# Operand offsets of the matmuls: moving operands and ring slots at 64 modulo 256, weights of the Strassen products at 128

## The chip, the cores and the metric
The kernel runs on one core of a Trainium2 chip, as one program. The metric is the device time of one execution in microseconds; three runs of the kernel before gave 3319.55 us as their median (3316.45 to 3319.96). A core has TensorE (PE, matrix products, with the loading of weights shown as PEld), VectorE (DVE), ScalarE (ACT), GpSimd (POOL) and SyncE (SP, which here only issues DMAs). Operands of PE lie in SBUF: 128 partitions, in each of them a stretch of bytes in which every tensor has an offset. Results go to PSUM, in this kernel eight banks named PA to PD, two each.

## What is computed
Four transformer layers at 512 tokens of width 1024, all in float32. The first two layers are: FFN, mixer (stick-breaking attention, latent attention, gated convolution, output projection), FFN, and a gated embedding. The last two are a mixer (sparse attention with an index, then dilated attention, each with attention to 256 memory tokens) and an FFN. Each step begins with an RMS norm and ends in a residual sum. What this document is about is mostly the six FFNs, in the reference

```python
def swiglu(x, w_gate, w_up, w_down):
    return (jax.nn.silu(x @ w_gate) * (x @ w_up)) @ w_down
```

with `w_gate` and `w_up` 1024 x 2816 and `w_down` 2816 x 1024.

## The kernel before
Activations are held transposed: a tile such as `X` is 128 partitions x 8 chunks x 512 tokens, and a chunk is the moving operand of a matmul. A float32 product is made of three matmuls in the one-pass type `fp32r`: every operand is split into a high part, rounded to `fp32r`, and the low rest, and PE adds high weights x high operand, low weights x high operand, high weights x low operand. `HH` and `HL` are high and low part of the normed input, `HIDH` and `HIDL` those of the FFN's hidden layer, `NH` and `NL` those of the memory tokens.

Weights come as pieces of 512 KB, that is 128 x 1024 floats or eight tiles of 128 x 128. A piece lands in a slot of 8 KB a partition. `slot_at` lists the slots' offsets: 0 to 3 are the ring, 4 to 10 lie inside other regions that are free at the time. Three tensors lie on each slot: `raw` (as landed, 4 KB), `WL` (the low part, on top of `raw`) and `WH` (the high part, the second 4 KB). SP issues the loads, POOL or ACT makes `WH`, POOL or DVE makes `WL`, and PE waits for a semaphore ahead of each piece. In a plain piece (`piece`, L754 to L756; `chunk_high` and `chunk_low`, L762 to L766) each of eight weight tiles meets a moving operand of 512 columns.

In an FFN, the 22 blocks of hidden units are 4 plain ones and 9 pairs. A pair is computed by a Strassen-like scheme with seven products in place of eight (`pair`, `product`, L904 to L906). A product is one slot of weights, 8 tiles, with three matmuls of 256 columns each: 24 matmuls. Products 0, 3 and 5 have a half of `HH`/`HL` as moving operand, products 1, 2, 4 and 6 a sum of token halves, `TH`/`TL` (from `TF`, four of each, made once in an FFN by DVE and ACT and placed at `sum_at`). `PART_SLOTS` says which slot holds the weights of which product. The weights of a product are loaded (SP, L552), summed where the scheme wants it (POOL, L663 to L674, and one adding DMA, L656), then split: the high part by ACT (L1702), the low part by DVE (`low`, L2247). Order on each engine is fixed by the program; products run in the order 0 to 6, and PE waits ahead of each for `part_lo` (the low part of its weights) and ahead of some for `seeded` or `left_read`, with which ACT (L1742) and DVE hand it a prepared PSUM bank. Then follows the down projection over `HIDH`/`HIDL` with ring slots; where the next step works by token halves its last chunk is done in 256-column matmuls (`half_piece`, L1021 to L1023).

All offsets are given out one after the other by `region`, from the first free byte of SBUF (16,512 after rounding up to 32). One large region `ar` of 88 KB is used for the hidden layer, the projections and much else in turn. Counted modulo 256, the layout before has `HH`, `HL`, ring slots, slots 4 to 7 and `ar` at 128, slots 8, 9 and 10 at 192, `TH` and `TL` at 64. The layer's norm gains and other vectors are one tile `VALL`, loaded by ACT's queue ahead of the input `X` (L1568 is the helper that issues it), and read column by column as scale factors.

Of the kernel before, what the change touches and what calls it, by code (L numbers as in the profile page):

```python
# [8 lines left out]
P = 128  # L9
D, S, DEPTH = 1024, 512, 2  # L10
KD = D // P
QB = S // P
# [31 lines left out]
RING = 4  # L44
# [8 lines left out]
NV = V_CONV + 6  # L53
# [3 lines left out]
NW = W_INV + 3  # L57
# [74 lines left out]
def program(nc, A, trips):  # L132
# [5 lines left out]
    def region(n):  # L138
        o = at[0]
        at[0] += n  # L140
        assert at[0] <= nc.sbuf_usable_end, at[0]
        return o

    def sb(name, shape, dt=F32, offset=None):
        n = int(np.prod(shape[1:])) * (2 if dt == BF16 else 4)
        o = region(-(-n // 32) * 32) if offset is None else offset
        return nc.alloc_sbuf_tensor_at(name, list(shape), dt, offset=o)

    KB, LINE = 1024, 128
    X = sb("X", [P, KD, S])  # L150
    HHo, HLo = region(16 * KB), region(16 * KB)
    HH = sb("HH", [P, KD, S], F32R, offset=HHo)
    HL = sb("HL", [P, KD, S], F32R, offset=HLo)
    slot_at = [region(8 * KB) for _ in range(RING)]
    RS = sb("RS", [P, S])
    RYo = region(2 * KB)
    RY = sb("RY", [P, S], offset=RYo)
    YSS = sb("YSS", [P, S])
    identb = sb("identb", [P, P], BF16)
    region(LINE // 2)  # L160
    SQo = region(4 * KB)
# [4 lines left out]
    Yo = region(16 * KB)  # L166
# [4 lines left out]
    mb = sb("mb", [P, NM], BF16)  # L171
    VALL = sb("VALL", [P, DEPTH * NV + NW])
    tabM = sb("tabM", [P, 2, S])
    scalars = sb("scalars", [P, 4])
    zero, epsc, lnsc = (scalars[:, i:i + 1] for i in range(3))
    stat = sb("stat", [P, 8, 4])
    top8 = sb("top8", [P, QB, 8])
    WIT = sb("WIT", [P, QB, IDXH], offset=RYo)
    region(5 * LINE // 2)
    ar = region(88 * KB)  # L180
    slot_at += [ar + 72 * KB, ar + 80 * KB, ar + 28 * KB, ar + 36 * KB, ar + 64 * KB - 7 * LINE // 2, SQo, Yo + 8 * KB]
    alike = lambda x, y, ahead=0: (y - x - ahead) % (2 * LINE) == 0
    assert all(alike(slot_at[j], o) for j in range(RING + 4) for o in (HHo, HLo, ar))
    assert all((slot_at[j] - HHo) % (4 * LINE) == 5 * LINE // 2 for j in (8, 9, 10))
    raw = [sb(f"raw{j}", [P, TILES * P], offset=o) for j, o in enumerate(slot_at)]
# [5 lines left out]
    BF = sb("BF", [P, KD, S], offset=ar + 8 * KB)  # L191
    sum_at = [ar + 48 * KB - 9 * LINE // 2, ar + 56 * KB - 9 * LINE // 2, ar + 72 * KB - LINE // 2, ar + 80 * KB - LINE // 2]
    assert all(alike(o, slot_at[0], LINE // 2) for o in sum_at)
    TF = [sb(f"TF{i}", [P, HALF_K, HALF], offset=o) for i, o in enumerate(sum_at)]
# [115 lines left out]
    W_AT = DEPTH * NV  # L310
    w_col = lambda c: VALL[:, W_AT + c:W_AT + c + 1]
    at_layer = [0]
    v_col = lambda c: VALL[:, at_layer[0] * NV + c:at_layer[0] * NV + c + 1]

# [170 lines left out]
    SPARE = RING + 2  # L485
    PART_SLOTS = (8, 0, 1, 9, 2, 10, 3)
    LAST_PLAIN_OF_RING = lambda normed: 7 if normed else 4
# [1076 lines left out]
    def _(act):  # L1564
        n = Counts(act, credit, trips)

        def load(dst, src, s):
            act.dma_start(dst, src).then_inc(s, 16)  # L1568

        act.sem_inc(out_free, 2)  # L1570
        act.sem_inc(vt_done, 2)
        load(VALL[:], A["vec"], vec_in)
        for k in range(0, KD, 2):
# [397 lines left out]

        act.wait_ge(vec_in, 16)
        act.wait_ge(consts_ok, 1)
# [83 lines left out]
    def _(dve):  # L2057
# [619 lines left out]
        dve.memset(epsc[:], EPS).then_inc(consts_ok, 1)  # L2677
        dve.wait_ge(vec_in, 16)
        for k in range(KD):
# [13 lines left out]
        for layer in range(DEPTH):  # L2693
            post = VALL[:, layer * NV:layer * NV + 2 * KD]
            step(dve.tensor_scalar(post, post, 0.5, None, ALU.mult))
# [36 lines left out]
        for kind in ("dsa", "dil"):  # L2732
            dve.wait_ge(rs_ready, n.full(rs_ready))
            if kind == "dsa":
# [19 lines left out]
                for p in range(INDEX, INDEX + 4):  # L2754
                    i = 6 * (p - INDEX) + 2
# [224 lines left out]
```

## Time and profile before

| | |
|---|---|
| median of three runs | 3319.55 us |
| the profiled execution | 3313.52 us, span 3312.4 us |
| PE busy | 3199.0 us, 97% of the span |
| DVE, ACT, POOL busy | 2052.8, 1359.3, 1349.4 us |
| granted PE clock, mean | 0.990 |
| chain that ended last | PE 76%, DVE 9%, POOL 4%, ACT 4%, issue 4%, DMA 3% |

The span runs from the first to the last instruction, and 1.1 us lie around it. The ends of matmuls are modelled in this profile: a matmul is shown longer than the time to the next one's start, and two of them overlap. How fast PE goes is therefore read from the distance between starts, or from comparing durations of the same shape. Idle time of an engine that isn't the bottleneck costs nothing.

### The profile page before, as it was taken

The numbers are of one execution on the slowest core, as the hardware profiler recorded it, in microseconds if no ns is written. First come the engines' busy times: TensorE is split into PE (matmuls) and PEld (weight loads), VectorE is DVE, ScalarE is ACT, GpSimd is POOL, SyncE is SP. The second block draws the span as 40 slices with busy tenths as digits, with TensorE's granted clock in tenths as the row PEclk, the third lists the DMA queues.
The fourth block names the chain that finished last, engine by engine and source line by source line (L and its number), as shares of the span: only waits on it lengthen the run. The fifth ranks groups of instructions, "written<-read, shape, count | busy, mean of one in ns | idle before, by whom it ended". The sixth has DMA issues, their size and how long they took to land.

```text
span 3312.4 us, 50521 instructions
## 1 busy us (share of the span) xinstructions
PE 3199.0 (97%) x19480; PEld 2724.8 (82%) x19487; DVE 2052.8 (62%) x2671; ACT 1359.3 (41%) x2335; POOL 1349.4 (41%) x643
## 2 busy tenths in 40 slices
PE   8999999999999999999999999998999999999998
PEld 6998875789977899877579987765689987879987
DVE  6774444577646876355477765678477733477753
ACT  5553225344435455322434543324434531154542
POOL 6320562544116541065174404656554107735300
PEclk9999999999999999999999999999999999999999
DMA  4543221145332454322025533211145433215532
GB/s 156 157 148 106 89 88 33 64 152 158 116 124 83 129 169 122 105 83 89 14 102 153 157 115 113 102 64 39 45 140 155 135 106 110 83 46 153 163 117 96
DMA packets 99965, 362.50 MB, mean 109 GB/s; under 512 B 11088, under 2 KB 11344, under 8 KB 99536
## 3 DMA queue, kind: packets, MB, share of 16 engines
q1 hardware_dynamic: 88704, 320.90, 29.0%
q0 software_dynamic: 7776, 28.32, 5.1%
q10 hardware_dynamic: 3312, 10.86, 0.9%
q8 instruction: 122, 2.00, 0.2%
q14 instruction: 51, 0.42, 0.0%
HBM read 355.84 MB, written 4.19 MB: 109 GB/s over the span
## 4 chain that ended last, share of the span: by engine, by line
PE 76%; DVE 9%; POOL 4%; ACT 4%; issue 4%; DMA 3%; DVEq 0%; ACTq 0%; POOLq 0%; SPq 0%
PE psC L754 4%; PE psC L756 4%; PE psC L755 4%; PE psA L754 4%; PE psA L756 4%; PE psA L755 4%; PE psD L904 2%; PE psD L906 2%; PE psD L905 2%; PE psB L904 2%; PE psB L906 2%; PE psB L905 2%; PE psC L904 2%; PE psC L906 2%; PE psC L905 2%
## 5 line engine op out<-in xcount | busy, mean ns | idle before, releaser
L634 POOL TENSOR_TENSOR WH<-raw,scalars 128x1024 fp32r<-128x1024 f32 (+1 forms) x194 | 379.1, 1954 | 1192.3 <-DMA raw<-in_w 1127.0
L2247 DVE TENSOR_TENSOR WL<-raw,WH 128x1024 fp32r<-128x1024 f32 x324 | 441.4, 1365 | 74.6 <-POOL raw L668 46.4
L636 POOL TENSOR_TENSOR WL<-raw,WH 128x1024 fp32r<-128x1024 f32 (+1 forms) x194 | 472.4, 2435 | 15.2
L1702 ACT ACTIVATE WH<-raw 128x1024 fp32r<-128x1024 f32 x324 | 340.7, 1054 | 37.4 <-DMA raw<-in_ws 25.8
L2323 DVE TENSOR_TENSOR WL<-raw,WH 128x1024 fp32r<-128x1024 f32 (+1 forms) x144 | 163.1, 1135 | 291.9 <-ACT WH L1723 291.5
L663 POOL TENSOR_TENSOR raw<-raw,Y 128x1024 f32<-128x1024 f32 x54 | 133.7, 2476 | 509.1 <-DMA raw<-in_ws 509.1
L1723 ACT ACTIVATE WH<-raw 128x1024 fp32r<-128x1024 f32 (+1 forms) x144 | 141.8, 988 | 346.4 <-DMA raw<-in_w 346.4
L754 PE MATMUL psA<-HH,WH 128*128 128x512 f32 x560 | 229.9, 410 | 0.0
L756 PE MATMUL psA<-HL,WH 128*128 128x512 f32 x560 | 218.4, 390 | 0.0
L755 PE MATMUL psA<-HH,WL 128*128 128x512 f32 x560 | 218.0, 389 | 0.0
L904 PE MATMUL psD<-TH,WH 128*128 128x256 f32 x720 | 200.6, 279 | 2.3 <-ACT psD L1742 2.0
L905 PE MATMUL psD<-TH,WL 128*128 128x256 f32 x720 | 199.4, 277 | 0.0
L906 PE MATMUL psD<-TL,WH 128*128 128x256 f32 x720 | 199.3, 277 | 0.0
L754 PE MATMUL psC<-HIDH,WH 128*128 128x512 f32 x484 | 188.8, 390 | 5.6 <-DVE WL L2323 5.6
L755 PE MATMUL psC<-HIDH,WL 128*128 128x512 f32 x484 | 188.3, 389 | 0.0
L756 PE MATMUL psC<-HIDL,WH 128*128 128x512 f32 x484 | 188.3, 389 | 0.0
L904 PE MATMUL psB<-TH,WH 128*128 128x256 f32 x576 | 160.7, 279 | 5.1 <-ACT psB L1742 4.8
L674 POOL TENSOR_TENSOR raw<-raw,raw 128x1024 f32<-128x1024 f32 x54 | 143.8, 2663 | 40.1 <-PE psB L906 21.8
L905 PE MATMUL psB<-TH,WL 128*128 128x256 f32 x576 | 159.4, 277 | 0.0
L906 PE MATMUL psB<-TL,WH 128*128 128x256 f32 x576 | 159.4, 277 | 0.0
L904 PE MATMUL psC<-HH,WH 128*128 128x256 f32 x480 | 136.7, 285 | 11.4 <-DVE WL L2247 11.4
L668 POOL TENSOR_TENSOR raw<-raw,raw 128x1024 f32<-128x1024 f32 x54 | 134.5, 2491 | 11.3 <-POOL raw L663 10.6
(536 smaller groups left out, 9622.1 us busy)
## 6 DMA issues: line engine op xcount, KB each, us to landing
raw<-in_w SPq DMA_DIRECT2D x338, 512.0 KB, 3.5
raw<-in_ws SPq DMA_DIRECT2D x216, 512.0 KB, 3.6
Y<-in_ws SPq DMA_DIRECT2D x54, 512.0 KB, 4.6
raw<-in_ws POOLq DMA_DIRECT2D x54, 512.0 KB, 5.4
X<-in_x ACTq DMA_DIRECT2D x4, 512.0 KB, 9.9
NRAW<-in_mem ACTq DMA_DIRECT2D x2, 1024.0 KB, 6.8
out<-Y SPq DMA_DIRECT2D x8, 256.0 KB, 2.1
POSI<-in_pos ACTq DMA_DIRECT2D x4, 256.0 KB, 2.6
```

What stands on the lines that cost most here:

```text
L634: pool.tensor_tensor(WH[j][:, 0:w], raw[j][:, 0:w], zero[:, 0:1].broadcast_to([P, w]), ALU.subtract).then_inc(w_hi, 1)
L636: pool.tensor_tensor(WL[j][:, 0:w], raw[j][:, 0:w], WH[j][:, 0:w], ALU.subtract).then_inc(w_split, 1)
L674: pool.tensor_tensor(raw[slots[5]][:], raw[slots[2]][:], raw[slots[3]][:], ALU.add).then_inc(sum_ready, 1)
L754: pe.matmul(out, WH[slot][:, w], hi[:, t], start=start and t == 0, stop=False)
L755: pe.matmul(out, WL[slot][:, w], hi[:, t], start=False, stop=False)
L756: mm = pe.matmul(out, WH[slot][:, w], lo[:, t], start=False, stop=stop and t == tiles - 1)
L904: pe.matmul(o, WH[slot][:, w], hi[:, k], start=start and half == 0 and k == 0, stop=False, skip_group_check=True)
L905: pe.matmul(o, WL[slot][:, w], hi[:, k], start=False, stop=False, skip_group_check=True)
L906: mm = pe.matmul(o, WH[slot][:, w], lo[:, k], start=False, stop=half == 1 and k == HALF_K - 1, skip_group_check=True)
L1702: act.activation(WH[slots[i]][:], DX if i == 6 else raw[slots[i]][:], ACT.Copy).then_inc(part_hi, 1)
L2247: dve.tensor_tensor(WL[slots[i]][:], DX if i == 6 else raw[slots[i]][:], WH[slots[i]][:], ALU.subtract).then_inc(part_lo, 1)
L2323: dve.tensor_tensor(WL[j][:, 0:w], raw[j][:, 0:w], WH[j][:, 0:w], ALU.subtract).then_inc(down_lo, 1)
```

## The change
It moves tensors, and adds no matmul and no wait between the engines beyond the vector load. `top8` and a gap of 64 bytes go ahead of `HH`, so that `HH`, `HL`, the ring slots and `ar` begin at 64 modulo 256; each ring slot gets 64 free bytes behind it, and the vector tile is cut in four (`VEC0` to `VEC3`), three of which fill up between the slots. Four new slots, 11 to 14, are views of the ring slots 64 bytes on, at 128; slots 8, 9 and 10 are at 128 too. `PART_SLOTS` names 11 to 14 where it named 0 to 3, so every product has its weights at 128, in the same order of slots. The sums `TF`/`TH`/`TL` are at 64, as before. The vectors are loaded by four DMAs in place of one (`VEC3` first), ahead of `X` as before, and ACT and DVE wait for all four (64 in place of 16).

```diff
-    KB, LINE = 1024, 128
+    KB, LINE, NVEC = 1024, 128, 48
     X = sb("X", [P, KD, S])
+    top8 = sb("top8", [P, QB, 8])
+    region(LINE // 2)
     HHo, HLo = region(16 * KB), region(16 * KB)
...
-    slot_at = [region(8 * KB) for _ in range(RING)]
+    slot_at, vecs = [], []
+    for j in range(RING):
+        slot_at.append(region(8 * KB))
+        region(LINE // 2)
+        if j < RING - 1:
+            vecs.append(sb(f"VEC{j}", [P, NVEC]))
...
-    identb = sb("identb", [P, P], BF16)
-    region(LINE // 2)
     SQo = region(4 * KB)
...
-    VALL = sb("VALL", [P, DEPTH * NV + NW])
+    identb = sb("identb", [P, P], BF16)
+    vecs.append(sb("VEC3", [P, DEPTH * NV + NW - 3 * NVEC]))
...
-    top8 = sb("top8", [P, QB, 8])
     WIT = sb("WIT", [P, QB, IDXH], offset=RYo)
-    region(5 * LINE // 2)
     ar = region(88 * KB)
-    slot_at += [ar + 72 * KB, ar + 80 * KB, ar + 28 * KB, ar + 36 * KB, ar + 64 * KB - 7 * LINE // 2, SQo, Yo + 8 * KB]
+    slot_at += [ar + 72 * KB, ar + 80 * KB, ar + 28 * KB, ar + 36 * KB, ar + 64 * KB - 3 * LINE // 2, SQo, Yo + 8 * KB]
+    slot_at += [o + LINE // 2 for o in slot_at[0:RING]]
     alike = lambda x, y, ahead=0: (y - x - ahead) % (2 * LINE) == 0
     assert all(alike(slot_at[j], o) for j in range(RING + 4) for o in (HHo, HLo, ar))
-    assert all((slot_at[j] - HHo) % (4 * LINE) == 5 * LINE // 2 for j in (8, 9, 10))
+    assert all(alike(slot_at[0], slot_at[j], LINE // 2) for j in range(RING + 4, len(slot_at)))
...
-    sum_at = [ar + 48 * KB - 9 * LINE // 2, ar + 56 * KB - 9 * LINE // 2, ar + 72 * KB - LINE // 2, ar + 80 * KB - LINE // 2]
-    assert all(alike(o, slot_at[0], LINE // 2) for o in sum_at)
+    sum_at = [ar + 48 * KB - 2 * LINE, ar + 56 * KB - 2 * LINE, ar + 72 * KB, ar + 80 * KB]
...
-    w_col = lambda c: VALL[:, W_AT + c:W_AT + c + 1]
+    vec_at = lambda c, i: c - i * NVEC
+    columns = lambda c, w=1: vecs[min(c // NVEC, 3)][:, vec_at(c, min(c // NVEC, 3)):vec_at(c, min(c // NVEC, 3)) + w]
+    w_col = lambda c: columns(W_AT + c)
     at_layer = [0]
-    v_col = lambda c: VALL[:, at_layer[0] * NV + c:at_layer[0] * NV + c + 1]
+    v_col = lambda c: columns(at_layer[0] * NV + c)
...
-    PART_SLOTS = (8, 0, 1, 9, 2, 10, 3)
+    PART_SLOTS = (8, 11, 12, 9, 13, 10, 14)
...
-        load(VALL[:], A["vec"], vec_in)
+        for i in reversed(range(len(vecs))):
+            load(vecs[i][:], A["vec"][:, i * NVEC:DEPTH * NV + NW if i == 3 else (i + 1) * NVEC], vec_in)
...
-        act.wait_ge(vec_in, 16)
+        act.wait_ge(vec_in, 64)
...
-        dve.wait_ge(vec_in, 16)
+        dve.wait_ge(vec_in, 64)
...
-            post = VALL[:, layer * NV:layer * NV + 2 * KD]
+            post = columns(layer * NV, 2 * KD)
```

## Rows read from the trace of the kernel before

**Rows 1.** The page: busy time of each engine, and the chain that ended last.
```profile
PE 3199.0 (97%) x19480; PEld 2724.8 (82%) x19487; DVE 2052.8 (62%) x2671; ACT 1359.3 (41%) x2335; POOL 1349.4 (41%) x643
...
PE 76%; DVE 9%; POOL 4%; ACT 4%; issue 4%; DMA 3%; DVEq 0%; ACTq 0%; POOLq 0%; SPq 0%
```

**Rows 2.** PE's groups by line and shape: xcount | busy us, mean ns | idle before.
```profile
L755 PE MATMUL psC<-HIDH,WL 128*128 128x512 f32 x484 | 188.3, 389 | 0.0
...
L905 PE MATMUL psD<-TH,WL 128*128 128x256 f32 x720 | 199.4, 277 | 0.0
...
L905 PE MATMUL psC<-HH,WL 128*128 128x256 f32 x480 | 136.2, 284 | 0.0
...
L905 PE MATMUL psA<-HH,WL 128*128 128x256 f32 x384 | 107.8, 281 | 0.0
...
L1022 PE MATMUL psB<-HIDH,WL 128*128 128x256 f32 x44 | 12.5, 283 | 0.0
```

**Rows 3.** PE's timeline, 103.3 to 112.2 us, four products: start, duration, engine, line.
```profile
103.62 0.28 PE L904 MATMUL psC<-HH,WH 128*128 128x256 f32 x1
...
106.45 0.29 PE L904 MATMUL psC<-TH,WH 128*128 128x256 f32 x1
...
106.81 0.28 PE L904 MATMUL psC<-TH,WH 128*128 128x256 f32 x1
...
109.19 0.28 PE L904 MATMUL psD<-TH,WH 128*128 128x256 f32 x1
...
111.91 0.28 PE L904 MATMUL psC<-HH,WH 128*128 128x256 f32 x1
```

**Rows 4.** PE's timeline, 1757 to 1769 us: an HH product after a gap, then TH.
```profile
1762.03 0.36 PE L904 MATMUL psA<-HH,WH 128*128 128x256 f32 x1 [0.91 <-DVE WL L2247]
...
1763.49 0.28 PE L904 MATMUL psA<-HH,WH 128*128 128x256 f32 x1
...
1764.85 0.28 PE L904 MATMUL psA<-TH,WH 128*128 128x256 f32 x1
...
1767.56 0.28 PE L906 MATMUL psA<-TL,WH 128*128 128x256 f32 x1
```

**Rows 5.** PE's timeline, 2871 to 2878 us: the memory projection with NH and NL.
```profile
2871.06 0.28 PE L754 MATMUL psA<-NH,WH 128*128 128x256 f32 x1
...
2874.83 0.28 PE L756 MATMUL psA<-NL,WH 128*128 128x256 f32 x1
...
2875.36 0.28 PE L754 MATMUL psA<-NH,WH 128*128 128x256 f32 x1
...
2877.62 0.28 PE L756 MATMUL psA<-NL,WH 128*128 128x256 f32 x1
```

**Rows 6.** PE's timeline: first matmuls of three products entered after a gap.
```profile
79.29 0.39 PE L904 MATMUL psD<-TH,WH 128*128 128x256 f32 x1
...
89.64 0.39 PE L904 MATMUL psB<-TH,WH 128*128 128x256 f32 x1 [0.64 <-ACT psB L1742]
...
3030.17 0.39 PE L904 MATMUL psB<-TH,WH 128*128 128x256 f32 x1 [0.64 <-ACT psB L1742]
```

**Rows 7.** What PE waited for ahead of products: us in total, times, longest us.
```profile
PE psC L904 <- DVE WL L2247: 11.6, 5, 3.2
...
PE psB L904 <- ACT psB L1742: 4.8, 7, 0.8
```

**Rows 8.** VectorE's timeline, 132 to 147 us: low half of product 1's weights.
```profile
141.77 1.77 DVE L2247 TENSOR_TENSOR WL<-raw,WH 128x1024 fp32r<-128x1024 f32 x1
```

**Rows 9.** PE's timeline, 142.3 to 145.6 us: product 1 of the same pair begins.
```profile
145.29 0.29 PE L904 MATMUL psC<-TH,WH 128*128 128x256 f32 x1
```

**Rows 10.** Timeline of the start, 0 to 30 us.
```profile
1.00 0.41 ACTq L1568 DMA_DIRECT2D VALL<-in_vec  x1
...
1.44 2.25 ACTq L1568 DMA_DIRECT2D X<-in_x  x4
...
8.35 1.28 ACT L1625 ACT_TABLE_LOAD   x1 [8.35 <-DMA X<-in_x]
```

## The prediction
> **What bounds the kernel now.** Read the page first: TensorE (PE) is busy 97% of the 3312.4 us span and holds 76% of the chain that ended last [rows 1]. So an edit is worth what it does to the spacing of matmuls, wherever matmuls follow each other without a wait. Next come the groups by line and shape [rows 2]. A matmul's end is modelled, so its duration is no spacing, but it stands a fixed amount above it: the product matmuls with moving TH or TL (256 columns) show 277 ns, those with HH or HL 281 to 284, and the pieces of the down projection with 256 columns 283. The reader is to see that one shape has several prices, and that the name of the moving operand tells them apart. The spacing itself is read from starts in the timeline [rows 3]: a product is 24 matmuls, the HH product takes 106.45 - 103.62 = 2.83 us to the next one's start (117.9 ns a matmul), the TH product behind it 2.74 (114.2, with a slow start: 0.36 us for its first three), and a TH product behind a TH product 2.72 (113.3). Nothing idles there; the difference lies inside the stream.
>
> What differs between the two kinds is where they begin. From the layout, counting from the first free byte that the allocator gives (16,512), modulo 256: HH and HL begin at 128 and the weights multiplied with them (slots 8, 9, 10) at 192; TH and TL at 64 and their weights (ring slots 0 to 3) at 128. The distance from moving operand to weights is 64 in both; only the common offset differs.
>
> A second thing matters more, and it needs the products entered after an idle gap. At 1762.03 us an HH product begins after a wait [rows 4]: its last 12 matmuls, from 1763.49 to the next product's start at 1764.85, are 113.3 ns apart. An HH product can be fast too. The TH product behind it takes 2.71 us for 23 spacings, 117.8: a TH product can be slow. The same is seen in the memory projection, moving NH (64, weights at 128, like TH) [rows 5]: 117.8 ns from 2871.06 to 2874.83 (32 spacings), and after a short hitch 113.0 from 2875.36 to 2877.62 (20). So there are two modes. As long as the offsets stay the same and nothing waits, the mode stays. A step from one offset to the other turns it: HH slow to TH fast, TH fast to HH slow, HH fast to TH slow. A gap draws it anew. Of 21 TH products entered after a gap, 15 became fast, the first and the last of them at 79.29 and 3030.17 us [rows 6].
>
> **The change part by part.**
>
> *One offset for all products.* Afterwards HH, HL, TH, TL all begin at 64, and the weights of all seven products at 128 (slots 8 to 10 moved, ring slots seen through views 64 bytes on). That is TH's present pair of offsets everywhere, so the turns at product borders go. A pair of hidden blocks has seven products: three HH, three TH behind an HH or a border into one, one TH behind TH. Now: 3 x 2.83 + 3 x 2.74 + 2.72 = 19.43 us [rows 3]. All fast: 7 x 2.72 = 19.04, a gain of 0.39 us a pair, 56 ns a product. All slow: 24 x 117.8 ns = 2.827 us a product, 19.79 a pair, a loss of 0.36, 52 ns a product. There are 6 FFNs x 9 pairs x 7 = 378 products, so the bounds of this edit are -21 and +19.7 us. It has both signs because the mode is no longer turned back at each border, but kept.
>
> Where it counts: PE waits for VectorE's low halves and ScalarE's seeding at the start of each FFN and sometimes later [rows 7]; there VectorE's chain sets the pace and a faster PE waits longer. Behind an FFN's last gap PE sets the pace alone. Those last gaps stand at 89.64 in the first FFN and 3030.17 in the sixth [rows 6], with 797.7, 1179.8, 1808.7 and 2473.1 between (six in all; the fourth FFN has one more small hitch at 1867), and leave 53, 25, 39, 39, 53 and 53 products. The mode drawn at them: fast, slow, fast, slow (fast for the last 18), fast, fast. I take these same draws for the new kernel: (53 + 39 + 53 + 53) x 56 ns = 11.1 us gained, 25 x 52 = 1.3 lost, and the fourth gives 18 x 56 - 21 x 52 = -0.1. Sum: -9.7. The 116 products ahead of the gaps I take at nothing, since a wait ends last there; bounds 116 x 52 ns lost and 116 x 56 ns gained, 6 us either way.
>
> Does something else become late? The low half of product 1's weights is finished at 141.77 + 1.77 = 143.54 us and PE uses it at 145.29 [rows 8, 9]; 1.75 us is the smallest slack of a settled pair. The weights wait on PE's own progress, and from that release two products pass, which become 0.1 us shorter; the slack stays above 1.6.
>
> *Plain pieces and the down projection.* Moving operands and ring slots move from 128 to 64 together, distance 0 as before. Their 512-column matmuls show 389 ns [rows 2], and with the 163 ns by which a duration stands above the spacing (277 - 113.3) that is 226.7, twice 113.3: the fast price. I take nothing. The same view lists some 7,200 of them, so one ns each would be 7 us; no row shows this shape at other offsets. The 256-column pieces of the down projection (283 - 163 = 120 ns) also keep distance 0; 360 of them at 113.3 or back is 2.4 us, and the 192 with NH (moving operand now at 0, weights at 64) 0.9 us. Both stay at nothing, with these ends either way.
>
> *Modulo 512.* Weights minus moving operand was 320 modulo 512 in all products. By the new layout it is 64 in products 2 and 4, 320 in the others. No row shows 64. I take it as the same, and price the other case below.
>
> *The vectors in four loads.* ScalarE's queue issues the vector load in 0.41 us and the four x loads right behind it [rows 10]. Three more issues put x back by 3 x 0.41 to 0.56 = 1.2 to 1.7 us; x lands at 8.35, releases ScalarE, and its copies lead to the first matmul, so this is on the path: +1.3. Bounds 0 (x shares the DMA engines with six weight loads already queued, and might land as before) and 1.7. The waits for 64 instead of 16 stand on ScalarE and VectorE before the first copy; the vector loads are issued ahead of x, so x still lands last. Moving identb, top8 and the scratch tiles changes no instruction: 0.
>
> **Sum.** -9.7 + 1.3 = -8.4 us. The profiled execution took 3313.5 us (span 3312.4 and 1.1 around it), so 3305 for its like. The median of the runs shown, 3319.55, is 6.0 above that execution, and draws after gaps can differ in every run, so I put the sum on the median: **3311 us**.
>
> [...] In rows 3 the price of the same shape changes with the tile it reads. [...]
>
> **Rivals.**
> - *Offsets are not the cause.* Something else that HH has (rows 2 KB apart, high and low tiles 16 KB apart) makes it slow, and only x's delay is left: 3319.55 + 1.3 = 3321. For it: NH at TH's offsets starts slow. Against it: the fast HH product of rows 4.
> - *The slow mode is kept.* A gap draws slow and no border turns it back, as NH kept it for 72 matmuls. Place: the products behind each last gap, 262 of them; price 52 ns each, 13.6 us if all, 3319.55 + 13.6 + 1.3 = 3334. It decides from the point where more than some 47% of these products run slow (56 x (1 - f) - 52 f = 5 ns, x's delay spread over them). For it: 6 of 21 TH draws were slow. Against: 15 were not.
> - *512 counts.* Products 2 and 4 at distance 64 take 120 ns, as the down projection's 256-column pieces do: 24 x 120 = 2.88 instead of 2.72 or so, 0.16 us x 2 of 7 x 262 products = 12 us given back: 3323.
>
> **Chances.** Forecast, with 3303 to 3316 as its own range (all last draws fast plus half of the products ahead of the gaps, or one more long FFN slow): 0.55. Offsets not the cause: 0.12. Slow mode kept in most FFNs: 0.20. 512 counts: 0.13. A difference under 0.2%, 6.6 us, can hardly be measured here. Faster by more: 0.52 from the forecast and 0.03 from the others. Slower by more: 0.15 of the slow mode and 0.04 of 512. The rest, 0.26, is no change. The range goes from 3300 (all products fast and x late) to 3327 (slow mode in two thirds of the products).
>
> **What would show it.** Right: HH rows at 277 ns like TH, no slow first three matmuls at a border, HH products 2.72 us apart, the 512-column rows still at 389, the first x copy about 1.3 us later. The mode kept: whole FFNs with both HH and TH at 281. Wrong: HH at 281 next to TH at 277 as now (offsets not the cause); products 2 and 4 alone at 283 (512 counts); 512-column rows away from 389, which would move the time by more than all else.

## The result: slower by a third of a per cent

The changed kernel takes 3328.24 us (median of 20 runs, 3323.34 to 3339.03) against 3317.65 (20 runs, 3308.81 to 3329.14) for the kernel before: ratio 1.0032, 95% interval 1.0023 to 1.0042. The forecast was 3311. The profiled execution took 3324.67 us (span 3323.5), 11.2 over that of before.

From the page of the changed kernel, busy time and the chain that ended last:
```profile
PE 3197.6 (96%) x19480; PEld 2720.7 (82%) x19487; DVE 2049.0 (62%) x2671; ACT 1358.2 (41%) x2335; POOL 1351.2 (41%) x643
...
PE 69%; DVE 12%; POOL 5%; issue 5%; ACT 5%; DMA 4%; DVEq 0%; ACTq 0%; POOLq 0%; SPq 0%
```
PE's share of the chain fell from 76 to 69% [rows 1], and VectorE's rose from 9 to 12. So TensorE waits more often for the engines that make its weights.

PE's groups by line and shape (xcount | busy us, mean ns | idle before):
```profile
L911 PE MATMUL psD<-TH,WL 128*128 128x256 f32 x720 | 200.8, 279 | 0.0
...
L761 PE MATMUL psC<-HIDH,WL 128*128 128x512 f32 x484 | 188.4, 389 | 0.0
...
L911 PE MATMUL psC<-HH,WL 128*128 128x256 f32 x480 | 135.4, 282 | 0.0
...
L911 PE MATMUL psA<-HH,WL 128*128 128x256 f32 x384 | 107.1, 279 | 0.0
```
HH and TH no longer have prices of their own [rows 2]: both stand at 279 (282 in psC, which holds the first products of the stages), a mixture of 276 (113.3 ns from start to start) and 281 (117.8). The 512-column pieces stand at 389 as before. In both profiles, where steps follow without a wait, a duration of these shapes stands 162 to 164 ns above the distance to the next start (95% of the steps and more): 276 at 113.3, 281 at 117.8 and 283 at 120 ns with 256 columns, 389 at 226 to 227 with 512. So the prediction's 163 ns holds, and groups of one shape can be compared by their durations.

Where the 11.2 us lie, by the starts of products in the two profiles: the first product begins at 66.17 us instead of 62.31 (+3.9); the six feed-forward stages, first to last product, take 1080.5 instead of 1070.6 (+9.9); the stretches between and behind them are 2.7 shorter.

Inside the stages two things can be counted from the starts. A product is slow if its second half runs at 117.8 ns and not at 113.3, which costs 24 x 4.5 ns = 0.108 us. A wait is what the step into a product, and its first step, take over 113.3 ns. Before: 170 of 378 products slow and 18.1 us of waits. After: 201 slow and 26.6 us. The two differences, 3.3 and 8.5 us, make 11.8, near the 9.9. The clock doesn't make the two spacings: in the changed kernel the granted clock is 1.00 from 112 to 131 us, where products are fast, and 1.00 from 170 to 220 us, where they are slow.

PE's timeline of the changed kernel, first stage, and ScalarE's of the same time:
```profile
129.06 0.28 PE L910 MATMUL psA<-TH,WH 128*128 128x256 f32 x1
...
131.66 0.28 PE L912 MATMUL psA<-TL,WH 128*128 128x256 f32 x1
...
132.11 0.38 PE L910 MATMUL psB<-TH,WH 128*128 128x256 f32 x1 [0.17 <-ACT psB L1749]
...
132.57 0.28 PE L910 MATMUL psB<-TH,WH 128*128 128x256 f32 x1
...
135.04 0.28 PE L910 MATMUL psA<-HH,WH 128*128 128x256 f32 x1
```
```profile
129.22 0.38 ACT L1713 ACTIVATE Y<-psD 128x256 f32<-128x256 f32 x1 [1.28 <-DVE psD L2258]
129.50 1.05 ACT L1709 ACTIVATE WH<-Y 128x1024 fp32r<-128x1024 f32 x1
130.45 1.05 ACT L1709 ACTIVATE WH<-raw 128x1024 fp32r<-128x1024 f32 x1
131.39 0.59 ACT L1749 ACTIVATE psB<-psA 128x512 f32<-128x512 f32 x1
```
Product 1 runs fast (23 steps in 2.60 us, 113.0 ns). Product 2 must wait for ScalarE's seed, which ends at 131.98, and behind this wait it is slow (21 steps from 132.57 to 135.04, 117.6). The wait of the next pair draws once more, and slow again; of the 40 products from here to the end of the stage 39 are slow. That is the event: a wait of 0.4 us, and some 40 products at 0.108 us each behind it.

Why the seed is late is seen in the timeline of the producers one pair earlier; GpSimd's part of it:
```profile
118.62 2.40 POOL L669 TENSOR_TENSOR raw<-raw,Y 128x1024 f32<-128x1024 f32 x1 [10.57 <-DMA raw<-in_ws]
121.24 2.40 POOL L674 TENSOR_TENSOR raw<-raw,raw 128x1024 f32<-128x1024 f32 x1 [0.23 <-PE psD L912]
```
and VectorE's:
```profile
123.67 1.23 DVE L2254 TENSOR_TENSOR WL<-raw,WH 128x1024 fp32r<-128x1024 f32 x1 [1.05 <-POOL raw L674]
...
126.48 1.76 DVE L2254 TENSOR_TENSOR WL<-raw,WH 128x1024 fp32r<-128x1024 f32 x1
128.17 0.41 DVE L2264 TENSOR_TENSOR HID<-psD,Y 128x256 f32 x1
128.50 0.68 DVE L2258 SCALAR_TENSOR_TENSOR psD<-psD,RS 128x512 f32<-128x512 f32 x1
```
Product 1 ended as product 2 began, at 112.74. Its slot is free, the slice lands, GpSimd's two sums end at 123.64, VectorE's low halves and scaling (which stand in one queue) at 129.18, ScalarE's gate, two high parts and seed at 131.98. From product 2 to product 2 that is 19.37 us. A pair of fast products takes 7 x 2.72 = 19.04. So here a fast TensorE is 0.3 us ahead of its producers.

The loop is not equally long in all pairs. Wherever product 2 waits for the seed from the third pair on, some 13.5 us pass from the start of GpSimd's first sum to product 2. What varies is when the slice has landed: the sum starts 4.8 to 7.4 us behind product 2 (5.88 here). A fast pair leaves 19.04 - 13.5 = 5.5 us for it. In the fifth stage the sum starts 4.84, 5.25 and then 6.20 us behind product 2, and the seed leads the next product 2 by 0.70, 0.43 and then 0.13 us, with a wait. A slow pair takes 19.79 us and leaves 6.3. So it waits more rarely, but it does wait: of the 17 waits ahead of product 2 from the third pair on, 5 come after seven slow products. One of them, in the second stage, with the sum 6.87 us behind product 2:
```profile
830.22 2.40 POOL L669 TENSOR_TENSOR raw<-raw,Y 128x1024 f32<-128x1024 f32 x1 [11.20 <-DMA raw<-in_ws]
```
```profile
843.72 0.38 PE L910 MATMUL psB<-TH,WH 128*128 128x256 f32 x1 [0.43 <-ACT psB L1749]
```
Late seeds and late slices come together: where the seed led by less than 0.2 us, the next sum started 6.4 us behind product 2 (mean of 18 pairs), where it led by more than 0.5 us, 5.4 us (15 pairs). Which of the two brings the other about no experiment tells. Before, the settled pairs took 19.42, with 0.35 to 0.84 us between seed and product 2.

The waits that answer to [rows 7] (us in total, times, longest):
```profile
PE psC L910 <- DVE WL L2254: 11.6, 5, 3.1
...
PE psB L910 <- ACT psB L1749: 5.4, 10, 0.8
```
The first is as long as before; in the second there are 10 waits instead of 7.

The start, ScalarE's timeline:
```profile
0.99 1.97 ACTq L1574 DMA_DIRECT2D VEC<-in_vec  x4
3.00 2.27 ACTq L1574 DMA_DIRECT2D X<-in_x  x4
...
12.24 1.28 ACT L1632 ACT_TABLE_LOAD   x1 [12.24 <-DMA X<-in_x]
```
X is issued 1.56 us later than before [rows 10], but ScalarE is released 3.89 us later: the load is in flight for 9.2 us, not 6.9. Ahead of it in ScalarE's queue there are now four loads in place of one. From the list of DMA issues (KB each, median us from issue to landing), the changed kernel and then the kernel before:
```profile
VEC<-in_vec ACTq DMA_DIRECT2D x3, 24.0 KB, 5.7
```
```profile
VALL<-in_vec ACTq DMA_DIRECT2D x1, 104.5 KB, 4.0
```
The third of the four lands at 7.61 us and the last at 8.99 (the one of before at 5.00), and the first packets of X move at 7.63 us instead of 4.46. The six weight slices that SyncE issues from 1.02 us on land sooner than before, 7.5 us behind their issue (median) instead of 10.5. So X comes behind the small loads of its own queue. Whether their number, their rows of 192 bytes or the weight slices beside them make these loads slow is not shown.

### The profile page after: what moved, and what is told of

It reads as the page before. It is cut to its first block, busy times and chain, and to the rows that moved or that the text cites. A ratio compares the mean times of both kernels' runs of the same rounds, so it can differ in the third digit from the quotient of the medians.

```text
span 3323.5 us, 50524 instructions
## 1 busy us (share of the span) xinstructions
PE 3197.6 (96%) x19480; PEld 2720.7 (82%) x19487; DVE 2049.0 (62%) x2671; ACT 1358.2 (41%) x2335; POOL 1351.2 (41%) x643
## 2 busy tenths in 40 slices
DMA packets 100397, 362.50 MB, mean 109 GB/s; under 512 B 11648, under 2 KB 11776, under 8 KB 99968
## 4 chain that ended last, share of the span: by engine, by line
PE 69%; DVE 12%; POOL 5%; issue 5%; ACT 5%; DMA 4%; DVEq 0%; ACTq 0%; POOLq 0%; SPq 0%
PE psC L760 4%; PE psC L762 4%; PE psC L761 4%; PE psA L760 4%; PE psA L762 4%; PE psA L761 4%; DMA Y<-in_ws 3%; DVE WL L2254 2%; PE psD L910 2%; PE psD L911 2%; PE psD L912 2%; POOL raw L674 2%; ACT WH L1709 2%; POOL raw L669 2%; PE psA L993 2%
## 5 line engine op out<-in xcount | busy, mean ns | idle before, releaser
L680 POOL TENSOR_TENSOR raw<-raw,raw 128x1024 f32<-128x1024 f32 x54 | 148.3, 2747 | 33.4 <-PE psB L912 17.6
L910 PEld LDWEIGHTS psD<-TH,WH 128*128 128x128 f32 x720 | 135.9, 189 | 9.5 <-DVE WL L2254 4.6
```

Source lines behind the costliest of these rows:

```text
L910: pe.matmul(o, WH[slot][:, w], hi[:, k], start=start and half == 0 and k == 0, stop=False, skip_group_check=True)
```

## The experiments

One profile tells how often TensorE waited and which spacing it drew in that execution. The times of one kernel spread by up to 39 us (3286.64 to 3325.33 in the changed kernel with the split); that the draws differ between executions is my estimate from this spread, and so the medians and the counts of one line need not agree to the microsecond. The runs were made in several groups, in which the kernel before took between 3317.3 and 3321.1 us; a ratio is taken within its group and compares better than the microseconds.

| kernel | us | ratio to before, 95% | waits, us | slow of 378 |
|---|---|---|---|---|
| before | 3317.65 | 1 | 18.1 | 170 |
| after | 3328.24 | 1.0023 to 1.0042 | 26.6 | 201 |
| after, earlier seed | 3322.02 | 1.0000 to 1.0026 | 14.2 | 264 |
| before, earlier seed | 3315.05 | 0.9976 to 1.0001 | 20.3 | 178 |
| after, half of a sum left out | 3301.24 | 0.9923 to 0.9964 | 0.1 | 340 |
| before, half of a sum left out | 3284.61 | 0.9884 to 0.9925 | 0.5 | 165 |
| after, sum split | 3316.03 | 0.9956 to 1.0001 | 17.4 | 227 |
| before, sum split | 3304.57 | 0.9947 to 0.9984 | 9.9 | 166 |
| after, VEC0 to 2 late | 3320.76 | 0.9991 to 1.0021 | 34.6 | 105 |
| after, product 0 at 192 | 3321.42 | 0.9995 to 1.0028 | 37.5 | 107 |
| split, product 0 at 64 | 3325.30 | 1.0004 to 1.0035 | 9.5 | 339 |
| split, product 0 at 192 | 3302.86 | 0.9933 to 0.9966 | 12.4 | 116 |
| split, product 0 at 0 | 3300.88 | 0.9928 to 0.9963 | 18.8 | 62 |
| split, 192, VEC late, seed | 3299.41 | 0.9931 to 0.9966 | 8.9 | 180 |
| half of a sum, product 0 at 0 | 3278.06 | 0.9856 to 0.9902 | 13.5 | 21 |
| split, 0, VEC late | 3292.88 | 0.9909 to 0.9948 | 12.2 | 22 |
| split, 0, VEC late, seed | 3293.74 | 0.9914 to 0.9952 | 10.9 | 76 |

**The seed earlier** (on the changed kernel, and on the kernel before as a control).
```
                 high(6)
-                if not first:
-                    high(3)
                 act.wait_ge(part_used, n.full(part_used))
                 act.activation(b2, b0, ACT.Copy).then_inc(seeded, 1)
-                if first:
-                    high(3)
+                high(3)
```


> The changed kernel with one order changed: in every pair of products but the first, ScalarE copies the seed of product 2 (psB from psA) between the high parts of products 6 and 3, and no longer behind both, so it ends some 1.0 us earlier. Theory 1 (a fast pair of 19.04 us outruns the producers' loop of about 19.3 us from product 1's end by the sums to this seed; the slack of 0.7 us falls by 0.27 a pair until product 2 waits, and the spacing is drawn anew): the loop falls to about 18.3, the slack before product 2 stays above 1 us in fast pairs, the waits of 0.2 to 1.1 us before product 2 go, and a feed-forward stage that starts at 113.3 ns stays there. With two of three stages fast, the six stages together fall from 1080 us to 1056 to 1068, and the time to 3304 to 3316 us. Theory 2 (the producers are later for another reason, for instance the landings of the slices or VectorE's low halves, and the seed is only what came last): product 2 or 3 waits for another engine instead, the stages stay within 4 us of 1080, time 3324 to 3329.

> Control: the kernel before with the same earlier seed. Theory 1: its settled pairs take 19.42 us, longer than the loop of 19.3, so no slack erodes there; only the waits of the first pairs of each stage get shorter: the six stages lose 1 to 6 us of their 1071, time 3312 to 3317. If the seed bounded the kernel whatever the offsets (theory 2's opposite: a plain gain), it loses as much as the changed kernel does, 12 to 24 us.

Measured: 3322.02 (1.0013, 1.0000 to 1.0026), between the two ranges given, and 3315.05. The latter lies in its range, but its interval holds 1 and its profile has no fewer waits (20.3 us instead of 18.1), so no gain is shown there. The waits before product 2 went from 15.0 to 1.0 us in the changed kernel, but those before products 0 and 1, where VectorE's low halves come last, rose from 7.1 to 12.5:
```profile
PE psA L910 <- DVE WL L2251: 7.3, 12, 1.0
```
(That row reads 5.0 us in 7 waits in the changed kernel without this edit.) So the seed was only the last link, and Theory 1 was wrong in thinking that it bounds the loop alone. Theory 2's first half holds: another engine takes its place.

**Half of the first sum left out**, so that the loop is 1.2 us shorter and no order changes.
```
+            HW = TILES * P // 2
-            pool.tensor_tensor(raw[slots[1]][:], raw[slots[1]][:], DX, ALU.add)
+            pool.tensor_tensor(raw[slots[1]][:, 0:HW], raw[slots[1]][:, 0:HW], DX[:, 0:HW], ALU.add)
```


> The changed kernel with GpSimd's first sum (raw of product 1 += DX) over half of its columns; the other half of that sum is left out. It takes 1.2 us out of the producers' loop and touches neither ScalarE nor an offset. Theory 1: loop 19.3 to about 18.1 us, less than the fast pair's 19.04, so no slack is lost from pair to pair, waits before product 2 go, stages that start fast stay fast: the six stages 1056 to 1068 us instead of 1080, time 3304 to 3316. Theory 2 (the seed is late by ScalarE's own queue, not by the sums): nothing moves, 3325 to 3330.

> Control: the kernel before with the first sum over half of its columns (the other half is left out). Theory 1: as for the earlier seed, 1 to 6 us less, 3312 to 3317. If the sums bound both kernels alike, it loses 12 to 24 us as the changed kernel does.

Measured: 3301.24 and 3284.61. The loop is confirmed as the source of the waits: they are gone in both kernels. That the kernel before would lose only 1 to 6 us was wrong; its waits of 18 us came from the loop too, ahead of the settled pairs. (Of the 29.5 us between its two profiled spans 19.8 lie in the stages; 10 lie in the stretches between them, which no run explains.) And the stages of the changed kernel did not become fast: they drew the slow spacing at their first product, and without a wait nothing drew again (in the second stage one wait of 0.12 us did, and the 38 products behind it are fast). From PE's timeline in the fifth stage, first the changed kernel with half the sum, then the kernel before with it; each row begins a product:
```profile
2517.29 0.28 PE L912 MATMUL psC<-HH,WH 128*128 128x256 f32 x1
...
2520.11 0.28 PE L912 MATMUL psC<-TH,WH 128*128 128x256 f32 x1
...
2522.94 0.28 PE L912 MATMUL psD<-TH,WH 128*128 128x256 f32 x1
...
2525.77 0.28 PE L912 MATMUL psC<-HH,WH 128*128 128x256 f32 x1
```
```profile
2499.28 0.28 PE L906 MATMUL psC<-HH,WH 128*128 128x256 f32 x1
...
2502.10 0.29 PE L906 MATMUL psC<-TH,WH 128*128 128x256 f32 x1
...
2504.84 0.28 PE L906 MATMUL psD<-TH,WH 128*128 128x256 f32 x1
...
2507.56 0.28 PE L906 MATMUL psC<-HH,WH 128*128 128x256 f32 x1
```
Above, every product takes 2.82 to 2.83 us. Below, HH 2.82, TH 2.74 and 2.72: the border with another offset turns the spacing back to fast three times a pair, so that four of seven products are fast. With no waits on either side, the medians stand 16.6 us apart; 3.7 of it is the start, and the six stages take 1064.1 us against 1050.8. This is a second cause, beside the waits.

**The first sum split between GpSimd and VectorE**, the way to a shorter loop with all of the sum made.
```
-            pool.tensor_tensor(raw[slots[1]][:], raw[slots[1]][:], DX, ALU.add).then_inc(sum_ready, 1)
+            w = TILES * P if first else TILES * P // 2
+            pool.tensor_tensor(raw[slots[1]][:, 0:w], raw[slots[1]][:, 0:w], DX[:, 0:w], ALU.add).then_inc(sum_ready, 1)
...
+                pool.wait_ge(sum_half, n.full(sum_half))
...
                 scale(b0, 0, 1.0)
+                if not last:
+                    dve.wait_ge(c_in, n.full(c_in, 16))
+                    dve.wait_ge(d_in, n.full(d_in, 16))
+                    rest = slice(TILES * P // 2, TILES * P)
+                    dve.tensor_tensor(raw[slots[1]][:, rest], raw[slots[1]][:, rest], DX[:, rest], ALU.add).then_inc(sum_half, 1)
```


> The changed kernel, with the first sum of each pair but the first (raw of product 1 += DX) split: GpSimd adds one half of the columns, VectorE the other, behind its scaling of psA; every result stays whole. Theory 1 (the loop through the sums makes the waits): as with the half left out, the waits at product entries fall from 26.6 to under 3 us. Theory 3 (the second cause: at the new offsets a stage keeps the spacing that it drew, so without waits it stays at 113.3 or at 117.8 ns from its first product to its last, 171.4 or 178.0 us): each of the six stages lasts 172 to 175 or 177 to 180 us, nothing between; time 3276 (all fast) to 3308 (all slow), most likely 3296 to 3306. Rival (VectorE has no room for 0.65 us more, or GpSimd's half slows beside it): waits stay over 10 us and the time over 3315.

> Control: the kernel before with the same split sum. Theory 3: its products keep the pattern slow, fast, fast, slow, fast, slow, fast of 36 fast to 27 slow a stage whatever was drawn, because the offsets change at the product borders; without waits each stage takes 174.7 to 176.5 us, time 3284 to 3293, 10 us and more under the changed kernel with the split. If only the waits made the difference between the two offsets (theory 1 alone), both kernels with the split come within 5 us of each other.

Measured: 3316.03 and 3304.57. VectorE's half comes behind its scaling, GpSimd and VectorE in the third stage of the changed kernel with the split:
```profile
1173.91 1.29 POOL L671 TENSOR_TENSOR raw<-raw,Y 128x512 f32<-128x512 f32 x1 [9.69 <-DMA raw<-in_ws]
1175.98 2.40 POOL L677 TENSOR_TENSOR raw<-raw,raw 128x1024 f32<-128x1024 f32 x1 [0.78 <-DVE raw L2308]
```
```profile
1174.72 1.03 DVE L2308 TENSOR_TENSOR raw<-raw,Y 128x512 f32<-128x512 f32 x1
```
The next sum starts 2.07 us behind the first and not 2.62, so the split saves 0.55 us a pair, less than half of what leaving the half out does. It is enough for settled fast pairs: in this stage six of them follow each other, 19.04 us apart, with the seed 0.66 to 0.70 us ahead, no longer less from pair to pair. The waits of the first three or four pairs stay, and each draws; the stages take 177.5 to 180.8 us. That the waits would fall under 3 us, and that the kernel before would reach 3293, was wrong. The medians differ by 11.5 us, as Theory 3 expected, but the runs of the changed kernel with the split spread from 3286.64 to 3325.33 and the two intervals overlap, so the times alone don't show it. In the two profiles the stages take 1076.7 and 1063.4 us.

**The vectors behind the masks.**
```
+        load(vecs[3][:], A["vec"][:, 3 * NVEC:DEPTH * NV + NW], vec_in)
...
         load(MRAW[:], A["mask"], consts_in)
+        for i in range(3):
+            load(vecs[i][:], A["vec"][:, i * NVEC:(i + 1) * NVEC], vec_rest)
```


> The changed kernel with VEC3 alone loaded ahead of X; VEC0 to VEC2 are loaded behind the masks, with a semaphore of their own that VectorE waits for before it halves the post gains. Theory: the start is 3.9 us longer because X is issued at 3.00 instead of 1.44 us and then lands behind five weight slices; with one issue ahead X lands at 8.2 to 8.8 us, the first product starts at 62.2 to 63.0 instead of 66.2 us, and the time falls by 3 to 4.5 us to 3323 to 3326, the rest of the loss staying. Rival (the start is later for the rows of under 512 bytes or for GpSimd): first product still after 65.0, time within 1.5 us of the changed kernel.

Measured: 3320.76, under the range. ScalarE's timeline of it:
```profile
1.44 2.22 ACTq L1575 DMA_DIRECT2D X<-in_x  x4
...
7.96 1.28 ACT L1634 ACT_TABLE_LOAD   x1 [7.96 <-DMA X<-in_x]
```
The first product begins at 61.84 us instead of 66.17. So all of the longer start, 4.3 us, is the three loads ahead of X. Once X stands ahead of them, their short rows cost the start nothing: the page lists 11,649 packets under 512 bytes here and 11,648 in the changed kernel (11,088 before). The median fell by 7.5; the rest beyond the start I put down to nothing, since this profile drew another mixture (34.6 us of waits, 105 slow).

**Another offset for product 0 alone**, first without the split, then with it at three places.
```
-    slot_at += [..., ar + 64 * KB - 3 * LINE // 2, SQo, Yo + 8 * KB]
+    slot_at += [..., ar + 64 * KB - 3 * LINE // 2 + 64, SQo, Yo + 8 * KB]
```
(+64 puts its weights at 192 modulo 256, -64 at 64, +128 at 0; the moving operand stays at 64.)

> The changed kernel with one edit: the slot of product 0's weights begins at 192 modulo 256 instead of 128 (moving operand still at 64; the other six products untouched; the sum not split). It separates the offset from the waits. Theory 3 (the loss lies in a spacing that one wait makes slow and that at equal offsets stays slow to the stage's end; one border with another offset ends that): product 0 is slow in every pair, products 1 to 6 come back to 113.3 ns within a pair or two of each slow draw, the six stages fall from 1080 to 1064 to 1074 us although the waits stay near 25 us, time 3311 to 3322. Theory 1 alone (the waits are the loss): stages stay at 1076 to 1084 us, time 3324 to 3331.

> The changed kernel with the split sum, and with the slot of product 0's weights 64 bytes higher: they begin at 192 modulo 256, while the moving operand stays at 64 and the other six products stay at 128 and 64. Theory 3a (a change of offset at a product border sets the spacing anew, always in the same way, as in the kernel before): product 0 gets one spacing in all pairs and products 1 to 6 one in all pairs behind it; if that is the fast one each stage takes 172 to 174 us, time 3272 to 3284; if the slow one 177 to 180 us, 3300 to 3308. Theory 3b (only waits draw): the spacing goes through product 0 unchanged and stages differ among themselves, as with the split alone.

> The changed kernel with the split sum and product 0's weights at 64 modulo 256, the same offset as its moving operand. Theory 3: the border sets the spacing anew, product 0 has one spacing in all pairs (fast or slow isn't told by any run so far), products 1 to 6 one; if as good as with 192, 3298 to 3308 us; if product 0 is fast too, 3292 to 3300. If only the step to 192 does it, the stages look like the split alone, 3308 to 3320.

> The changed kernel with the split sum and product 0's weights at 0 modulo 256, moving operand at 64. Expectations as for 64: 3298 to 3308 us if the border resets the spacing as with 192, 3292 to 3300 if product 0 is fast too, 3308 to 3320 if it passes the spacing through.

Measured: 3321.42 without the split; with it 3302.86 at 192, 3325.30 at 64, 3300.88 at 0 (3316.03 with product 0 at 128 like the others). PE's timeline of product 0, 1, 2 in settled pairs of the fifth stage, weights of product 0 at 192:
```profile
2519.64 0.28 PE L913 MATMUL psC<-HH,WH 128*128 128x256 f32 x1
...
2522.48 0.28 PE L913 MATMUL psC<-TH,WH 128*128 128x256 f32 x1
...
2525.22 0.28 PE L913 MATMUL psD<-TH,WH 128*128 128x256 f32 x1
```
at 64:
```profile
2533.57 0.28 PE L913 MATMUL psC<-HH,WH 128*128 128x256 f32 x1
...
2536.45 0.28 PE L913 MATMUL psC<-TH,WH 128*128 128x256 f32 x1
...
2539.27 0.28 PE L913 MATMUL psD<-TH,WH 128*128 128x256 f32 x1
```
at 0, from product 6 of a pair that a wait had made slow:
```profile
2477.27 0.28 PE L913 MATMUL psB<-TH,WH 128*128 128x256 f32 x1
...
2480.11 0.28 PE L913 MATMUL psC<-HH,WH 128*128 128x256 f32 x1
...
2482.93 0.28 PE L913 MATMUL psC<-TH,WH 128*128 128x256 f32 x1
...
2485.65 0.28 PE L913 MATMUL psD<-TH,WH 128*128 128x256 f32 x1
```
At 192 product 0 takes 2.84 us (118.3 ns a matmul) in 52 of 54 pairs, and product 1 returns to 2.74 in 45 of 54 pairs. At 64, where weights and moving operand begin alike, product 0 takes 2.88 us (120 ns a matmul; 52 of 54 pairs) and product 1 behind it is slow in 52 of 54 pairs. At 0 product 0 keeps the spacing that it meets (2.82 here) and product 1 is fast in 53 of 54. One offset in seven thus decides for all seven. Theory 3a is right for the principle; its guess that product 0 has one spacing in all pairs holds at 192 and 64 and not at 0. As to the times, 3302.86 fell into the range for a slow spacing by luck, since most products are fast and 12.4 us of waits make up for it, and 3325.30 lies above every range given. Without the split the same edit at 192 halves the slow products (107 instead of 201), but its profile, of an execution 8 us over the median, has 37.5 us of waits and stages of 1083.3 us: the time of 3321.42 was foreseen, the waits and the stages were not. Neither the split nor product 0 at 192 has an interval that keeps clear of 1; together they have.

**Both causes away.**

> All edits that helped one by one, on the changed kernel: the sum split, product 0's weights at 192 modulo 256, the seed between high parts 6 and 3, VEC0 to VEC2 behind the masks. From the split with 192 (3302.9 us): start 66.5 to 62.2 us (minus 4), the waits before product 2 (10 us in that profile) to about 3 us (minus 5 to 8), settled pairs 19.18 us: 3288 to 3297 us. If the waits only move to products 0 and 1, as the earlier seed alone showed: 3296 to 3302.

> The changed kernel with the first sum over half of its columns (the other half is left out) and product 0's weights at 0 modulo 256. With the half sum alone there were no waits, all stages but part of one were slow (178.0 us each) and the time was 3301.2 us; with weights at 0 product 1 was fast in 53 of 54 pairs. If waits and kept spacing are the two causes and there is no third: no waits, every product from the second pair on at 113.3 ns, settled pairs 19.04 us, each stage 171.4 to 173 us, time 3262 to 3272 us. If fast pairs bring the waits back even with the shorter loop: stages of 174 to 178 us, 3280 to 3300.

> The changed kernel with the split sum, product 0's weights at 0 modulo 256, and VEC0 to VEC2 loaded behind the masks; its results are whole. From the split with 0 (3300.9 us): the start falls by 4.0 to 4.4 us and nothing else changes: 3293 to 3299 us. If another draw at the stage starts outweighs it: up to 3303.

> The same with the seed of product 2 between high parts 6 and 3. If the waits before product 2 in the first three pairs of a stage are the seed's (13.6 us in the profile of the split with 0), they fall to 2 or 3 us: 3283 to 3292 us. If they only move to products 0 and 1, as in the earlier kernels with this seed: 3292 to 3299, no different from the kernel without it.

These join the edits above. With half the sum left out and product 0 at 0: 3278.06, against 3301.24 with the half alone, 23 us less (21 by the ratios). In the profiles 319 fewer products are slow, which is some 34 us, and 13.4 us of waits come back; 357 of 378 products are fast. So 3262 to 3272 was missed. 5.7 us of the waits lie in the second stage, where the slice of product 1 reaches GpSimd 6.9 to 7.6 us behind the start of product 2, from the third pair on, and not 4.9 to 6.0 as in the first stage:
```profile
749.06 16.68 SPq L558 DMA_DIRECT2D raw<-in_ws  x4
```
```profile
755.58 1.28 POOL L671 TENSOR_TENSOR raw<-raw,Y 128x512 f32<-128x512 f32 x1 [11.10 <-DMA raw<-in_ws]
```
SyncE issues this load at 749.06, GpSimd can add at 755.58. Here the landing, the second half of Theory 2, does bound the loop. The seed leads by 0.13 us in these pairs and by 0.69 in those of the first stage, the same pairing of late seed and late slice as in the changed kernel; what brings it about is open.

The whole kernel with the split sum, product 0 at 0 and the vectors late takes 3292.88 us: ratio 0.9928 (0.9909 to 0.9948) to the kernel before, 35 us under the changed kernel (3293 to 3299 was expected). About half of the gain on the kernel before is not that of the offsets: with the split alone that kernel takes 3304.57, and the two intervals just touch. With half the sum left out in both, 3284.61 and 3278.06, they overlap. So what the offsets add where the producers are alike is hardly clear of noise. TH and HH, but for the first products in psC (281), stand at 276 ns alike:
```profile
L915 PE MATMUL psD<-TH,WL 128*128 128x256 f32 x720 | 198.9, 276 | 0.0
...
L915 PE MATMUL psA<-HH,WL 128*128 128x256 f32 x384 | 106.1, 276 | 0.0
```
The earlier seed adds nothing to it (3293.74), nor to the split with 192 (3299.41, expected 3288 to 3297): waits move to products 0 and 1.

## Why the prediction was wrong, step by step

- *Two spacings, kept at equal offsets, drawn anew by a wait: right.* Over the five profiles in which all seven products share their offsets (after, its seed, its half sum, its split, its vectors late), 1698 of 1708 borders without a wait (under some 0.07 us) keep the spacing. 93 of 145 waits inside stages drew fast.
- *"I take these same draws for the new kernel": the step that failed.* It took the last wait of each stage as a fixed event, behind which TensorE runs alone. But the waits come from the loop through the producers (leaving half of a sum out ends them), and the spacing feeds back on it: a fast pair (19.04 us) waits, and so draws again, when the slice takes over 5.5 us to the sum, a slow pair (19.79) only from 6.3 us on. So of the two kept spacings the slow one lasts longer. Five of six stages end slow. The term was forecast at -9.7 us and measured at +9.9.
- *"1.75 us is the smallest slack of a settled pair": wrong row.* The low half of product 1 is not what comes last. Between the seed's end and product 2 there were 0.35 to 0.84 us in the settled pairs of before, and the small gaps of [rows 6] named that seed as their releaser. The step went on to "the slack stays above 1.6" by counting the release from two products back; counted from the slot that product 1 frees to product 2 of the next pair it is a loop of a whole pair, and all seven products' gain comes off its slack.
- *Where the gain went:* at the prediction's own prices, 201 slow of 378 come out even (201 x 52 ns lost, 177 x 56 ns gained: +0.5 us). The loss in the stages is then the waits, 8.5 us more, which the prediction left as they were. Together 9.0, near the 9.9.
- *The rival "the slow mode is kept" was right in its mechanism and had 0.20.* Its point of decision was 47% slow of the 262 products behind the last gaps of before; 177 of them are slow (68%). It lacked the reason why slow lasts, and the waits.
- *Offsets not the cause, and 512 counts: refuted.* HH and TH now share 279 ns; products 2 and 4 run at 113.3 or 117.8 like the rest. Where the weights of product 0 begin, alone, made its spacing 120.0 ns (at 64) or 118.3 (at 192), or left it at the 113.3 or 117.8 that it met (at 0). Why, no run shows.
- *X's delay: right in place, a third in size.* +1.3 was forecast, with an upper bound of 1.7 from the issues alone; it is 3.9 in the profiles and 4.3 with the loads taken away. The term counted the three issues (1.56 us) and not the time that the small loads take ahead of X in the same queue: X was in flight for 9.2 us instead of 6.9 (and 6.5 with the loads taken away).
- *Plain pieces at nothing: right* (389 ns), and the down projection's 256-column pieces stay at 120 ns from start to start. (389 - 163 is 226, not 226.7; such pieces start 226 to 227 ns apart, so the reading holds.)

## What to carry to other kernels

When one engine is sped up inside a steady pattern, follow each wait back through the engines until the chain closes on the engine itself, and compare that loop's length, and how much it varies from round to round, with the new period; the slack of one row says nothing if the loop eats it pair by pair. Where a stream has two speeds and keeps one of them, ask which events change it and which speed causes these events. And one small change of state in each round can be worth more than making all rounds equal: here 64 or 128 bytes in one of seven slots, 3302.86 and 3300.88 us against 3316.03.

## What the runs showed of the hardware

- Where the weights of product 0 begin, with everything else equal, set the spacing of its 256-column matmuls and of those behind it. With the moving operand at 64 modulo 256, weights at 64 gave 120.0 ns (52 of 54 pairs) and a slow product behind (52 of 54); at 192 118.3 ns (2.84 us in 52 of 54) and a fast product behind (45 of 54); at 0 the spacing that product 0 met, and a fast product behind (53 of 54); at 128 the spacing that was there before (1698 of 1708 borders without a wait). Why is not shown.
- The spacing, 113.3 or 117.8 ns, is a state: at equal offsets it holds over product borders (1698 of 1708), and behind a wait, down to one of 0.10 us in the changed kernel, it can be another (93 of 145 waits in five profiles drew fast). Both stand at a granted clock of 1.00 (112 to 131 us, 170 to 220 us). What decides the draw is open.
- With three loads of 24 KB ahead of X in the same queue (5.7 us from issue to landing, median), X was issued 1.56 us later and landed 3.9 us later; with them behind the masks the first product began at 61.84 us instead of 66.17.
- The duration of a matmul with 256 or 512 columns stood 162 to 164 ns above the distance to the next start, at spacings of 113.3, 117.8, 120 and 226 to 227 ns.
